# First layer of the block compression in a decoder layer: its two inputs stored by residue, both head groups in one plain fp32 matmul

**Profiler page.** How to read it: one execution, slowest core, us unless ns; L and a number is a source line. 1 busy time by engine, 2 the same in 40 slices (tenths; PEclk the granted TensorE clock), 3 DMA queues, 4 the chain that set the end, 5 groups by cost and what they waited for, 6 DMA issues and landing times.

```text
span 545.7 us, 7246 instructions; the slowest of 8 cores (539.6 to 545.7 us)
## 1 busy us (share of the span) xinstructions
PE 503.6 (92%) x2676; PEld 424.9 (78%) x2676; DVE 350.0 (64%) x527; ACT 322.8 (59%) x514; POOL 66.6 (12%) x83
## 2 busy tenths in 40 slices
PE   0899999999799999999989999999967899999986
PEld 0688888898589988898867888878955578888865
DVE  1746075256574400000378999999988799999986
ACT  4734063245552533511489888888847498888874
POOL 2200000110001000000152241031131510000001
PEclk9999999999999999959999999999999899999999
DMA  7920000096885321000172323793215999999981
GB/s 212 326 92 32 1 1 1 0 284 226 247 213 210 107 78 39 1 0 1 27 271 82 112 78 117 204 342 113 85 40 171 308 346 336 313 331 345 319 306 38
DMA packets 26659, 86.70 MB, mean 159 GB/s; under 512 B 3872, under 2 KB 4512, under 8 KB 26528
## 3 DMA queue, kind: packets, MB, share of 16 engines
q1 hardware_dynamic: 26624, 86.24, 48.7%
HBM read 85.71 MB, written 0.52 MB: 158 GB/s over the span
## 4 chain that ended last, share of the span: by engine, by line
PE 68%; DVE 12%; DMA 8%; ACT 7%; issue 3%; SPq 1%; POOL 1%; ACTq 0%; DVEq 0%; POOLq 0%
PE ps L304 19%; PE ps L306 18%; PE ps L305 18%; DMA stage<-in_weights 5%; DVE w_lo L293 5%; PE ps L1317 3%; PE ps L993 3%; ACT w_hi L285 3%; DMA x_norm<-in_x 2%; DVE probs_t_lo L1254 2%; DVE probs L1241 2%; PE ps L1329 2%; PE ps L1330 1%; PE ps L1001 1%; DVE probs L1249 1%
## 5 line engine op out<-in xcount | busy, mean ns | idle before, releaser
L293 DVE TENSOR_TENSOR w_lo<-stage,w_hi 128x1024 fp32r<-128x1024 f32 (+2 forms) x146 | 179.3, 1257 | 65.5 <-ACT w_hi L285 63.3
L285 ACT ACTIVATE w_hi<-stage 128x1024 fp32r<-128x1024 f32 (+2 forms) x146 | 149.4, 1046 | 40.5 <-PE ps L306 27.3
L304 PE MATMUL ps<-w_hi,h_hi 128*128 128x512 f32 (+3 forms) x176 | 64.0, 364 | 4.8 <-DVE w_lo L293 4.5
L306 PE MATMUL ps<-w_hi,h_lo 128*128 128x512 f32 (+3 forms) x176 | 62.3, 354 | 0.0
L305 PE MATMUL ps<-w_lo,h_hi 128*128 128x512 f32 (+3 forms) x176 | 62.2, 354 | 0.0
L304 PE MATMUL ps<-w_hi,own_t_hi 128*128 128x512 f32 x120 | 48.5, 404 | 3.8 <-DVE w_lo L293 3.1
L305 PE MATMUL ps<-w_lo,own_t_hi 128*128 128x512 f32 x120 | 47.3, 394 | 0.0
L306 PE MATMUL ps<-w_hi,own_t_lo 128*128 128x512 f32 x120 | 47.2, 393 | 0.0
L1203 ACT ACTIVATE probs_t_hi<-ps 128x512 fp32r<-128x512 f32 x56 | 32.4, 596 | 16.8 <-PE ps L1330 10.9
L304 PEld LDWEIGHTS ps<-w_hi,h_hi 128*128 128x128 f32 x176 | 33.6, 191 | 9.7 <-DVE w_lo L293 4.6
L1254 DVE TENSOR_TENSOR probs_t_lo<-ps,probs_t_hi 128x512 fp32r<-128x512 f32 x56 | 36.9, 683 | 3.1 <-ACT probs_t_hi L1203 2.8
(11 more groups left out here) (212 smaller groups left out, 1012.6 us busy)
## 6 DMA issues: line engine op xcount, KB each, us to landing
stage<-in_weights SPq DMA_DIRECT2D x140, 512.0 KB, 10.5
x_norm<-in_x SPq DMA_DIRECT2D x8, 512.0 KB, 10.4
stage<-in_weights SPq DMA_DIRECT2D x4, 304.0 KB, 4.6
w1k<-in_w_k SPq DMA_DIRECT2D x1, 1152.0 KB, 8.9
stage<-in_weights SPq DMA_DIRECT2D x2, 384.0 KB, 5.2
dmat<-in_consts SPq DMA_DIRECT2D x1, 512.0 KB, 6.0
w1v<-in_w_v SPq DMA_DIRECT2D x1, 512.0 KB, 8.9
d_sel<-in_consts SPq DMA_DIRECT2D x1, 512.0 KB, 5.7
```

What stands on the lines that cost most here:

```text
L285: self.nc.scalar.activation(self.hi[u % self.PAIRS][:, 0:self.U.width(u)], self.stage(u), ACT.Copy)\
L293: self.nc.vector.tensor_tensor(self.lo[u % self.PAIRS][:, 0:w], self.stage(u), self.hi[u % self.PAIRS][:, 0:w].bitcast(F32), ALU.subtract)\
L304: nc.tensor.matmul(out, a[0], b[0], start=start, stop=False)
L306: return nc.tensor.matmul(out, a[1], b[0], start=False, stop=stop)
```

**Old kernel.**

| what | value |
|---|---|
| runs of the kernel before | 559.32, 556.81 and 571.93 us, median 559.32 us |
| profiled execution, span from first to last instruction | 545.7 us on core 3, the slowest of 8 (539.6 to 545.7 us) |
| median of the runs less this span | 13.6 us |
| TensorE busy | 503.6 us, 92% of the span |
| VectorE, ScalarE, GpSimd busy | 350.0, 322.8 and 66.6 us |
| first layer for keys and for values (L993, L1001) | 14.3 and 7.4 us busy, 64 passes each |

**Computes.**

```python
CMP_LEN, CMP_STRIDE = 32, 16          # SEQ 1024, NSA_GROUPS 2, key width 96, value width 64
def compress_blocks(src, pe, w1, w2):             # src: (B, S, G, d) -> (B, G, Nc, d)
    n_cmp = (S - CMP_LEN) // CMP_STRIDE + 1       # 63 blocks
    idx = jnp.arange(n_cmp)[:, None] * CMP_STRIDE + jnp.arange(CMP_LEN)[None, :]
    blocks = src[:, idx] + pe[:, None, :]
    blocks = blocks.transpose(0, 3, 1, 2, 4).reshape(B_, G, n_cmp, CMP_LEN * d)
    return jax.nn.gelu(blocks @ w1) @ w2
k_cmp = compress_blocks(k_c, pe_k, w1_k, w2_k)    # d = 96
v_cmp = compress_blocks(v_c, pe_v, w1_v, w2_v)    # d = 64
```

**Modification.** The stored layout of the compression's inputs and the matmuls that read it are changed.

- `kc` becomes [96 channels, 2 groups, 16 residues, 67 columns]: token t lies at residue t mod 16, column t div 16. `vc` becomes one tile [128, 2 groups, 8, 67] with even and odd positions of a block on the lower and upper partitions, each token once. Columns 64 and 65 of a residue hold the position embedding, the last column is set to zero by GpSimd.
- Position l of a block is then residue l mod 16 from column l div 16 on, 66 neighbouring columns for each group.
- `hidden_keys` has 32 matmuls of 2 x 66 = 132 columns. The values have 16 matmuls of 132 columns for both groups together, in place of 32 of 65.
- ScalarE's copies out of PSUM read `ps` with a step of 16 elements (`piece`); each of the eight copies for `vc` takes 256 elements instead of 512. Four small copies of the position embedding from own tiles (`pe_parts`) stand ahead of the copies of the keys on ScalarE, behind a wait for six transfers.
- SyncE issues six transfers where there were ten, all ahead of the former wait for `ret_summed`, which is gone.
- VectorE copies one bias column for both value groups, ScalarE runs one Gelu for both; two more settings to zero on GpSimd.
- TensorE waits for `keyed`, `pe_copied`, `zeroed` and `loaded` ahead of the first layer; the wait for the fourth unit's copies moves behind the values' first layer.

```diff
-CMPW = SEQ + CMP_LEN
-CMPN = NB + 1
+CMPN = NB + 2
+CMPC = NB + 3
...
-        self.vc = [K.place("vc0", [P, CMPW], F32, z + 50.25), K.place("vc1", [P, CMPW], F32, x + 24.25)]
-        self.kc = K.place("kc", [DK, NG, CMPW], F32, x)
+        self.kc = K.place("kc", [DK, NG, CMP_STRIDE, CMPC], F32, x)
+        self.vc = K.place("vc", [P, NG, CMP_STRIDE // 2, CMPC], F32, x + 8.375)
...
+    def piece(self, n, h, row, rows, name, g, at, e):
+
+        src = self.K.ps[row:row + rows, 2 * n + h, :]
+        if name == "ks":
+            return src, self.ks[at:at + rows, g, halves[h]]
+        chunks = slice(h * NB // 2, (h + 1) * NB // 2)
+        if name == "kc":
+            return src.rearrange("p (c r) -> p r c", r=CMP_STRIDE), self.kc[at:at + rows, g, :, chunks]
+        return src.rearrange("p (c r e) -> p e r c", r=CMP_STRIDE // 2, e=2)[:, e], self.vc[at:at + rows, g, :, chunks]
...
         sp.dma_start(self.w1k[:], A["w1_k"]).then_inc(self.loaded, 16)
-        for g in range(NG):
-            sp.dma_start(self.kc[:, g, SEQ:], A["pe_k"]).then_inc(self.loaded, 16)
         sp.dma_start(self.w1v[:], A["w1_v"]).then_inc(self.loaded, 16)
+        sp.dma_start(self.pe_k[:], A["pe_k"]).then_inc(self.loaded, 16)
+        sp.dma_start(self.pe_v[:], A["pe_v"]).then_inc(self.loaded, 16)
...
-        sp.wait_ge(K.ret_summed, 1)
-        for g in range(NG):
-            for e in range(2):
-                sp.dma_start(self.vc[g][e * DV:(e + 1) * DV, SEQ - e:CMPW - e], A["pe_v"]).then_inc(self.loaded, 16)
...
+        for tile in (self.kc, self.vc):
+            nc.gpsimd.memset(tile[:, :, :, CMPC - 1:CMPC], 0.0).then_inc(self.zeroed, 1)
...
+    def pe_parts(self):
+
+        for g in range(NG):
+            for tile, pe, r in ((self.kc, self.pe_k, CMP_STRIDE), (self.vc, self.pe_v, CMP_STRIDE // 2)):
+                yield pe[:].rearrange("p (c r) -> p r c", r=r), tile[:, g, :, NB:NB + 2]
...
+        act.wait_ge(self.loaded, 16 * 6)
+        for src, dst in self.pe_parts():
+            nc.scalar.activation(dst, src, ACT.Copy).then_inc(self.pe_copied, 1)
...
-                for row, rows, name, g, at, early in KEY_UNITS[n][1]:
-                    first = max(early, h * HALF)
-                    nc.scalar.activation(self.place[name][g][at:at + rows, first - early:(h + 1) * HALF - early],
-                                         K.ps[row:row + rows, 2 * n + h, first - h * HALF:], ACT.Copy).then_inc(self.keyed, 1)
+                for spec in KEY_UNITS[n][1]:
+                    src, dst = self.piece(n, h, *spec)
+                    nc.scalar.activation(dst, src, ACT.Copy).then_inc(self.keyed, 1)
...
-        def hidden_keys():
-            pe.wait_ge(self.loaded, 16 * 10)
-            pe.wait_ge(self.keyed, self.copies[3])
-            for l in range(CMP_LEN):
-                m = nc.tensor.matmul(self.hid_k, self.w1k[:, l, :], self.kc[:, :, l:l + CMP_STRIDE * (CMPN - 1) + 1:CMP_STRIDE],
-                                     start=(l == 0), stop=(l == CMP_LEN - 1))
-            m.then_inc(self.hidden, 1)
-
-        def hidden_values():
-            pe.wait_ge(self.keyed, self.copies[4])
-            for g in range(NG):
-                for l in range(0, CMP_LEN, 2):
-                    m = nc.tensor.matmul(self.hid_v[g], self.w1v[:, l // 2, :], self.vc[g][:, l:l + CMP_STRIDE * (CMPN - 1) + 1:CMP_STRIDE],
-                                         start=(l == 0), stop=(l == CMP_LEN - 2))
-            m.then_inc(self.hidden, 1)
...
+        pe.wait_ge(self.keyed, self.copies[3])
+        pe.wait_ge(self.pe_copied, 2 * NG)
+        pe.wait_ge(self.zeroed, 5)
+        pe.wait_ge(self.loaded, 16 * 6)
+        for l in range(CMP_LEN):
+            c, r = divmod(l, CMP_STRIDE)
+            m = nc.tensor.matmul(self.hid_k, self.w1k[:, l, :], self.kc[:, :, r, c:c + CMPN], start=(l == 0), stop=(l == CMP_LEN - 1))
+        m.then_inc(self.hidden, 1)
+        window_keys(0, self.w0)
+
+        for l in range(0, CMP_LEN, 2):
+            c, r = divmod(l // 2, CMP_STRIDE // 2)
+            m = nc.tensor.matmul(self.hid_v, self.w1v[:, l // 2, :], self.vc[:, :, r, c:c + CMPN], start=(l == 0), stop=(l == CMP_LEN - 2))
+        m.then_inc(self.hidden, 1)
+        pe.wait_ge(self.keyed, self.copies[4])
+        window_keys(1, self.w0 + 1)
```

More of the change, by code:

```diff
@@ L758 @@
     KW_COLS = (slice(0, HALF), slice(HALF, WKEYS))
-    HID_K, HID_V, MAP_K, MAP_V = 4, (5, 6), 7, 4
+    HID_K, HID_V, MAP_K, MAP_V = 4, 5, 7, 4
     HPB = 4
@@ L789, in __init__ @@
         S = K.S
-        (self.v0, self.v1), (self.k0, self.k1), (self.w0, self.w1) = (units_of(S, n) for n in ("values", "keys", "kw"))
+        (self.v0, self.v1), (self.k0, self.k1) = (units_of(S, n) for n in ("values", "keys"))
+        self.w0, self.w1 = units_of(S, "kw")
         K.kv_masked, K.kv_low, K.kv_ks_low, K.kv_q_low, K.kv_mapped, K.kv_q_turned =\
@@ L799, in __init__ @@
         self.done = [sum(1 for j in self.jobs if j[0] <= t) for t in range(NT)]
-        self.place = {"kc": [self.kc[:, g, :] for g in range(NG)], "ks": [self.ks[:, g, :] for g in range(NG)], "vc": self.vc}
         self.hid_k = K.ps[0:DK, self.HID_K, 0:NG * CMPN].rearrange("p (g n) -> p g n", g=NG)
-        self.hid_v = [K.ps[0:DV, b, 0:CMPN] for b in self.HID_V]
+        self.hid_v = K.ps[0:DV, self.HID_V, 0:NG * CMPN].rearrange("p (g n) -> p g n", g=NG)
         self.out_k = K.ps[0:DK, self.MAP_K, 0:NG * NCMP]
@@ L860, in scalar @@
                 act.wait_ge(*((self.half0, n + 1) if h == 0 else (S.used, u + 1)))
-                for row, rows, name, g, at, early in KEY_UNITS[n][1]:
-                    first = max(early, h * HALF)
-                    nc.scalar.activation(self.place[name][g][at:at + rows, first - early:(h + 1) * HALF - early],
-                                         K.ps[row:row + rows, 2 * n + h, first - h * HALF:], ACT.Copy).then_inc(self.keyed, 1)
+                for spec in KEY_UNITS[n][1]:
+                    src, dst = self.piece(n, h, *spec)
+                    nc.scalar.activation(dst, src, ACT.Copy).then_inc(self.keyed, 1)
         for g, u in enumerate(range(self.w0, self.w1)):
             S.split_high(act, u + S.PAIRS)
[L867 to L874, removed]
+            act.wait_ge(self.biased, 1 + g)
+            hidden, active, rows = ((self.hid_k, self.gk, DK), (self.hid_v, self.gv, DV))[g]
+            nc.scalar.activation(active[:], hidden[:, :, 0:NCMP], ACT.Gelu_apprx_tanh, bias=self.bias[0:rows, g:g + 1])\
+                .then_inc(self.active, 1)
             act.wait_ge(S.used, u + 1)
@@ L920, in vector @@
         for g, u in enumerate(range(self.w0, self.w1)):
[L922 to L928, removed]
+            hidden, rows = ((self.hid_k, DK), (self.hid_v, DV))[g]
+            dve.wait_ge(self.hidden, g + 1)
+            nc.vector.tensor_copy(self.bias[0:rows, g:g + 1], hidden[:, 0, NB:NB + 1]).then_inc(self.biased, 1)
             S.split_low(dve, u + S.PAIRS)
@@ L987, in tensor, with window_keys @@
                 m.then_inc(self.half0 if h == 0 else S.used, 1)
[L989 to L1006 removed]
+        def window_keys(g, u):
             pe.wait_ge(S.low_made, u + 1)
[L1008 removed]
             for h in range(2):
@@ L1025, in tensor @@
         turn_queries(1)
-        pe.wait_ge(self.active, 3)
+        pe.wait_ge(self.active, 2)
         for g in range(NG):
@@ L1765 @@
     shared["w1_v"] = np.ascontiguousarray(w1.transpose(1, 0, 2))
+    shared["pe_k"] = np.ascontiguousarray(np.asarray(inputs["cmp_pe_k"])[0].T)
+    pe = np.asarray(inputs["cmp_pe_v"])[0].reshape(2, CMP_STRIDE // 2, 2, DV)
+    shared["pe_v"] = np.ascontiguousarray(pe.transpose(2, 3, 0, 1).reshape(P, -1))
     maps = []
```

16 lines of the change are left out of this document (8 added, 8 removed).

**Predicted.** TensorE, busy 92% of the span, was taken as the bound; keys 6.9, values 3.7 and window keys 1.4 us sum to 12.0 us off 559.3, giving 547.3 us, range 544 to 552.

**Effect.** Faster: a run takes 2.3% less time than it did.

The changed kernel takes 544.6 us (median of 4 runs, 544.37 to 544.86) against 558.3 us of the kernel before (median of 4 runs). The ratio is 0.9773, 95% interval 0.9749 to 0.9798: 12.7 us gained, 11.3 to 14.0. Times of one kernel fall into a fast group and slower ones, in which some cores show a lower granted clock, and only times of like groups are compared: the median of 558.3 us holds one slower run of 571.9 us, without which it is 557.3 us. The forecast was 547.3 us and a gain of 12.0.

A forecast was written before the change was run, and what follows sets the result against it.

The forecast's parts named there:

- That TensorE's series are what counts here: From values to window keys TensorE runs without a stop, so time taken off both first layers moves what follows.
- Keys, 7.3 us: Keys' first layer: 64 passes of 132 neighbouring columns at 113.8 ns take 7.3 us instead of 14.15, gaining 6.9 us.
- Values, 3.6 us: Values' first layer: 32 passes of 132 columns take 3.6 us instead of 7.32, gaining 3.7 us.
- Slow window keys, 1.4 us: Window keys behind the keys' first layer: seven slow matmuls regain full pace if the clock stays up, gaining 1.4 us.
- Rival 1: Clock still falls in the keys' first layer: gain only 7.1 us, time 552.2 us; chance 0.09.
- ScalarE's copies at no cost: ScalarE's stepped PSUM copies for kc and vc cost 0, covered by TensorE's keys; up to 3.6 us without cover.
- rival 4: ScalarE's stepped copies (y us per 256 elements) delay the keys' first layer; gain gone at y = 2.5 us; chance 0.03.
- Transfers, the position embedding's four copies, VectorE, GpSimd and the moved waits at no cost: Side edits around both first layers: each cost 0; the position embedding's copies at most 1.2 us if uncovered.
- Rival 3, swallowed later: Gain lost in the feed-forward stretch, perhaps bound by transfers there: 559.3 us, no change; chance 0.03.
- The step that failed: Whole kernel: the 13.6 us between profiled span, 545.7 us, and median of runs, 559.3 us, was carried over unchanged.
- The sign and size against 2%: Whole kernel: gain of 2.15%, just beyond 2%; chances 0.48 faster by over 2%, 0.50 within, 0.02 slower.

The follow-up runs named there:

- dense reads: Kernel before with layout, copies and transfers kept, but both first layers read neighbouring columns (other blocks than the reference's): 536.0 us against 548.1, ratio 0.9778.
- The change a second time: Changed kernel, unedited, on a chip showing the lower clock: lowest times 545.7 us against 557.5 of the kernel before, usual ones 564.8 against 577.1.

**Why the prediction was right, and where it was not.**

- *That TensorE's series are what counts here*: right. The stretch from the keys' series to the values' second layer went from 39.5 to 27.5 us, 12.0 us, and the times follow with 12.7, 12.4 and 12 us in three comparisons.
- *Keys, 7.3 us*: 7.26. The slope between 128 and 256 columns gave 113.8 ns a pass; 113.4 were measured. The hit is good to 1% and no better: for the 130 neighbouring columns of the dense reads the same slope gives 112.1 ns, and 110.8 were measured (7.09 / 64).
- *Values, 3.6 us*: 3.77. Most passes start 111 to 118 ns apart, but the second only 164 ns after the first, which a sum of passes leaves out. The term was 0.1 us too large a gain.
- *Slow window keys, 1.4 us*: right. None of them is slow in the change or with the keys alone changed, which gained 1.6 us there. Rival 1 had 0.09 and didn't come: no profile of a kernel with dense reads shows a fall in either series. That it falls in the stepped keys' series because of the step is shown by the dense reads; why not in the stepped values' series is open.
- *ScalarE's copies at no cost*: right, and the cover was tested. The sizes were off: the stepped kc copy costs 0.015 us more, while a copy of half the elements saves 0.2 us and not 0.3. A part of a copy is fixed: the position embedding's copies of 32 elements take 0.23 us, and on the line from there to 0.605 us for 512 lies 0.40 us for 256. At y = 0.40 us rival 4 was far away.
- *Transfers, the position embedding's four copies, VectorE, GpSimd and the moved waits at no cost*: nothing in the chains contradicts it, and the dense reads, which have none of these edits, gain as much as the change: the stretch is 27.42 us against 27.49, and the times agree within their intervals, which together leave some 2 us open.
- *Rival 3, swallowed later*: did not come. With the lower clock in the feed-forward part and without it the gain is 12 us.
- *The step that failed is what lies around the span.* The prediction carried 13.6 us over "unchanged" from the profiled span to the median. It is not a surrounding: two profiles with their own times have 1.7 and 1.9 us around the slowest span. The rest is that the span of the earlier trace rows had full clock in the feed-forward part, and the 559 us most likely not. For those runs no clock is on record, but on the chip of the experiment "The change a second time" a run of 557.5 us has cores of 555.7 us at 0.937, and all four runs of the change in the result have cores at 0.944 to 0.953. The sum didn't depend on it: the 13.6 us are added and taken off again, and the lower clock acts on stretches that the change doesn't touch. So it isn't why the forecast time was 2.7 us too high. Of these, 2.0 us are the base, 559.3 us against the 557.3 us that the ratio compares, and 0.7 us the gain, 12.7 against 12.0, whose interval holds 12.0. That put the measured 544.6 us close to the lower end of the range, 544.
- *The sign and size against 2%*: the gain of 2.27% lies where the text put it, just beyond. With 0.48 for more than 2% and 0.50 for less, on which side it fell was open by the text itself, and is luck.

**What to carry to other kernels.**

Look at the ns per column of each matmul series, not at its busy share: 1.7 against 0.86 ns for plain fp32 pointed to the moving operand's step, and one kernel that reads neighbouring columns of the same tile, whatever they mean, prices a new layout before it is written. Pay for the new order in the copy out of PSUM, where a step of 16 elements cost 0.015 us of 0.6 and lay under TensorE's work. And take a profile's own time beside its span before a sum is carried from the one to the median of other executions; a transfer that ends last in the chain may have an equal behind it.

**What the runs showed of the hardware that was not expected.**

A granted clock between the two levels: 0.81, which none of the first rows had, held for up to 130 us at a time in the feed-forward part. It comes on pairs of cores. In the execution of "The change a second time" cores 0 and 1, 4 and 5, and 6 and 7 have 0.949 to 0.952 in the mean, 2 and 3 have 0.995 and 0.993. In the changed kernel's first profile TensorE of core 7 was busy for 25.39 of the 30 us in which it set in (400 to 430) and for all of the 50 us behind; another chip kept 1.00 with the same kernel and the same load. For one kernel it costs some 11 us (531.3 us of span without, 542.5 with).

It isn't confined to the feed-forward part. The changed kernel's first profile has it early too (core 7), and with the values' groups not joined cores 6 and 7 hold it for 162 us, from 24 to 186 us, while core 4 beside them keeps 1.00 (stretch, length, PE PEld DVE ACT POOL, PEclk, DMA share, GB/s; first core 7 of the change, then core 4 and core 6 of the other kernel):

```profile
111.00:127.00 16.00, 16.00 (x95) 14.68 (x94) 7.37 (x10) 6.20 (x7) 0.35 (x1) 0.84 0.91 273
30.00:180.00 150.00, 149.82 (x828) 130.28 (x827) 78.88 (x122) 64.09 (x98) 6.43 (x11) 1.00 0.40 120
30.00:180.00 150.00, 150.00 (x660) 128.55 (x659) 71.52 (x96) 59.20 (x85) 3.82 (x4) 0.81 0.37 104
```

Those two cores start the keys' series at 245 us, the other six at 223 to 227 us, and their spans are 564 us. That is the usual time of that chip, 565 us, against its lowest of 546: the difference is made before the keys' series begins, and so doesn't touch what the change gains.

The Trainium skill (TensorE: Matmul & The Clock Gate, Seeing it yourself) states a limit of 13/16 for a whole die once three of its cores run dense matmuls. The level agrees. That it holds a whole die agrees with the changed kernel's first profile, where all eight cores have 0.81 to 0.83 from 430 to 480 us, but not with the execution in which cores 2 and 3 kept full clock; and load alone doesn't bring it on here.

And a fall of the clock that costs a series nothing (14.15 us of stepped passes, 221 ns each at either level) costs over 40% where the passes are short: 112 ns a pass before, 160 ns after, most likely because their weight loads then set the pace.
